# Gate and up weights in 4 MB units, and a regrouped first and last expert

## The chip, the cores and the metric

The kernel runs on one core of a Trainium2 chip. The metric is the device time of one execution in microseconds; the time given is the median of several runs. The inputs are float32.

## The reference

One encoder layer over 256 tokens of 1024 channels: a Fourier mixer and a windowed attention side by side, their output projection added to x, and then a mixture of experts. The last part has nearly all of the weights: 32 experts with 2048 x 1024 (gate and up) and 1024 x 1024 (down) float32 weights each, which is 12 MB an expert.

```python
x = x + mix @ w_out[l]
h2 = rmsnorm(x, norm2[l]).reshape(b * s, d)
# moe_ffn: top 4 of 32 experts per token
gates = jax.nn.softmax(top_vals, axis=-1)
gu = xb @ w_gate_up[e] + b_gate_up[e]
g = jnp.minimum(gu[:, ::2], SWIGLU_LIMIT)
up = jnp.clip(gu[:, 1::2], -SWIGLU_LIMIT, SWIGLU_LIMIT)
act = g * jax.nn.sigmoid(g * SWIGLU_ALPHA) * (up + 1.0)
y = act @ w_down[e] + b_down[e]      # weighted by the gate, summed over a token's experts
```

## The kernel before

SyncE streams the weights of every expert through SBUF: gate and up as four 2 MB units, each 128 partitions by 16 KB (two rows of the matrix), in a ring of two experts, and down as two 2 MB units. For each expert TensorE picks up to 64 tokens with a one-hot product, multiplies them with gate and up, transposes the result, multiplies with down and adds the product into four PSUM banks through a second one-hot product. SyncE issues the load of a unit when TensorE has released its buffer (`gu_used`, `dn_used`), so the order of the loads is the order in which TensorE finishes. The dense part of the layer comes first, while the loads of the first two experts are issued between its stages. The last expert has its last units split, so that TensorE can begin on a part; the residual x2 is added to the four PSUM banks during the first expert.

Of the kernel before, what the change touches and what calls it, by code (L numbers as in the profile page):

```python
# [33 lines left out]
P = 128  # L34
# [22 lines left out]
LAST_DN = 4  # L57
MIXED = E // 4
# [56 lines left out]
def hybrid_layer(nc, x, norm1, w_in, q_norm, k_norm, sinks, rel_bias, w_fourier, g_fourier_out, g_attn_out,  # L115
# [8 lines left out]
    gu = [sb(f"gu{q}", [UNIT], F32, 16 * q) for q in range(GU_RING)]  # L124
# [9 lines left out]
    ch_w = sb("ch_w", [G, 2, FC], F32, 53.0625)  # L134
# [27 lines left out]
    x_sb = sb("x_sb", [NT, D], F32, 185.5)  # L162
# [21 lines left out]
    rows2_sb = sb("rows2_sb", [2 * P], F32, 62.0625)  # L184
# [35 lines left out]
    x_in = [sem(f"x_in{h}") for h in range(2)]  # L220
    win_in = [sem(f"win_in{k}") for k in range(KD)]
    winf_in = sem("winf_in")
    woutf_in, wouta_in, bias_out, toep_in, late_in = (sem(n) for n in ("woutf_in", "wouta_in", "bias_out", "toep_in", "late_in"))
    gu_in = [sem(f"gu_in{i}") for i in range(GU_RING)]
# [15 lines left out]
    last_gu_in, last_dn_in = sem("last_gu_in"), sem("last_rows_of_dn_in")  # L240
    dn_half_used, dn_half_in = sem("dn_half_used"), sem("dn_half_in")
    last_y = [sem(f"last_y{h}") for h in range(2)]
# [21 lines left out]

    block = nc.Block()
# [4 lines left out]
    def _(sp):  # L270
        def load_x(h):
            for t in range(NT):
                sp.dma_start(x_sb[:, t, h * HALF:(h + 1) * HALF], x[0, t * P:(t + 1) * P, h * HALF:(h + 1) * HALF]).then_inc(x_in[h], 16)

        load_x(0)
        w_in_v = w_in[0].rearrange("(k p) n -> p k n", p=P)
        for k in range(KD):
            sp.dma_start(w_in_sb[:, k, FW:INW], w_in_v[:, k, FW:INW]).then_inc(win_in[k], 16)
            if k == 2:
                sp.wait_ge(x_in[0], 16 * NT)  # L280
                load_x(1)
# [18 lines left out]
        sp.dma_start(w_router_sb[:, :, :].rearrange("p (k r) n -> p k (r n)", r=2), w_router[0].rearrange("(k p r) n -> p k (r n)", p=P, r=2)).then_inc(late_in, 16)  # L300
# [14 lines left out]
        load_gu(sp, 1, 0, GU_UNITS)  # L315
        sp.wait_ge(s["pv_ps"], 2)
# [17 lines left out]

        def first_dn():
# [10 lines left out]
        last_pair = load_count(sp, 0)  # L346
        next_gu(0, 0)
# [3 lines left out]
        with sp.Fori(1, MIXED) as g:  # L351
            for p in range(2):
                next_gu(g, p)
                next_dn(g, p)
        sp.wait_ge(s["bgu_ps"], 1)
        sp.dma_start(b_down_sb[0:E, :], b_down[0]).then_inc(bdown_in, 16)
        for p in range(2):
            next_gu(MIXED, p, range(2 - p))
            next_dn(MIXED, p)
            next_gu(MIXED, p, range(2 - p, GU_UNITS))  # L360
        last_but_one = load_count(sp, 1)
        with sp.Fori(MIXED + 1, last_but_one) as g:
            for p in range(2):
                next_dn(g, p)
                next_gu(g, p)
# [3 lines left out]
        next_gu(last_but_one, 1, range(GU_UNITS - 1))  # L369

        sp.wait_ge(gu_used, 2 * GU_UNITS * last_but_one + 2 * GU_UNITS)
        for a, done in enumerate((last_gu_in, gu_in[GU_RING - 1])):
            sp.dma_start(gu[GU_RING - 1][:, :].rearrange("p (r n) -> p r n", r=2)[:, :, a * D:(a + 1) * D],
                         w_gu_v[E - 1, GU_UNITS - 1].rearrange("p (r n) -> p r n", r=2)[:, :, a * D:(a + 1) * D]).then_inc(done, 16)
        for q in range(LAST_DN):
            sp.wait_ge(gu_used, 2 * GU_UNITS * last_pair + (q + 1))
            if q < LAST_DN - 1:
                sp.dma_start(gu[q][:, 0:2 * D], w_dn_v[E - 1, q // 2][:, q % 2 * 2 * D:(q % 2 + 1) * 2 * D]).then_inc(gu_in[q], 16)
                continue
            sp.dma_start(gu[q][:, 0:D], w_dn_v[E - 1, 1][:, 2 * D:3 * D]).then_inc(gu_in[q], 16)  # L380
            sp.dma_start(gu[q][:, D:2 * D], w_dn_v[E - 1, 1][:, 3 * D:4 * D]).then_inc(last_dn_in, 16)
# [79 lines left out]
    def _(a):  # L461
# [4 lines left out]
        a.dma_start(rows_sb[0:KD, :], norm1.rearrange("l (a p) -> (l a) p", p=P)).then_inc(norm_in, 16)  # L466
        a.dma_start(rows_sb[COL_F:COL_A, :], g_fourier_out.rearrange("l (a p) -> (l a) p", p=P)).then_inc(rows_in, 16)
# [4 lines left out]
        a.dma_start(rows2_sb[0:KD // 2, :], norm2.rearrange("l (q n) -> (l q) n", n=2 * P)).then_inc(rows_in, 16)  # L472

        for h in range(2):
            a.wait_ge(x_in[h], 16 * NT)
# [48 lines left out]
        def second_norm(t, halves, dst):  # L524
# [4 lines left out]
            nc.scalar.activation(junk2[:, lo:hi], x_sb[:, t, lo:hi], ACT.Square, accum_out=dst).then_inc(s["sq_done"], 1)  # L529
# [19 lines left out]
        exps_of_logits(1)  # L549
        a.wait_ge(s["bgu_ps"], 1)  # L550
        for j in range(2):
            copy(b_gu[:, j, :].rearrange("p (c m) -> p m c", m=4),
                 bank[3][:, 2 * P * j:2 * P * (j + 1)].rearrange("p (m c) -> p m c", m=4)).then_inc(s["bgu_sb"], 1)

        def iteration(g, p, last=False):
# [7 lines left out]
            copy(gu_sb[:, 0, :], bank[0][:, :]).then_inc(gu_copied, 1)  # L563
            a.wait_ge(gu_used, 2 * GU_UNITS * g + GU_UNITS * (p + 1))
            copy(gu_sb[:, 1, :], bank[1][:, :]).then_inc(gu_copied, 1)
            for half in range(2):
                a.wait_ge(gate_ready, 2 * i + (half + 1))
                nc.scalar.activation(half_sig[:, half, :], gate_c[:, half, :], ACT.Tanh, scale=ALPHA / 2).then_inc(sig_ready, 1)  # L568
# [30 lines left out]
    def _(v):  # L599
# [115 lines left out]
        def fourier_rows(t):  # L715
            for h in range(2):
                v.wait_ge(s["projf_ps"], 2 * t + h + 1)
                xs = x_sb[:, t, h * HALF:(h + 1) * HALF]
                nc.vector.scalar_tensor_tensor(out=xs, in0=bank[4 + 2 * t + h][:, :], scalar=rstdf[:, t:t + 1], in1=xs,
# [24 lines left out]
        def second_rows(t, halves):  # L744

            for h in halves:
                v.wait_ge(s["rstd_ready"], 4 + 2 * t)
                v.wait_ge(s["proj_ps"], 2 * t + h + 1)
                xs = x_sb[:, t, h * 512:(h + 1) * 512]
                nc.vector.scalar_tensor_tensor(out=xs, in0=bank[4 + 2 * t + h][:, :], scalar=rstda[:, t:t + 1], in1=xs,  # L750
# [151 lines left out]
    def _(pe):  # L902
# [6 lines left out]
        for n in range(2):  # L909
            unread(4 * P)  # L910
# [4 lines left out]
        def columns():  # L915
# [3 lines left out]
            for r in range(2):  # L919
                tr(bank[2][:, COL_2:NCOLS].rearrange("p (q r) -> p r q", r=2)[:, r], rows2_sb[0:KD // 2, :].rearrange("q (p r) -> q r p", r=2)[:, r],  # L920
                   c("ident", KD // 2)[:, 0:KD // 2])
# [28 lines left out]
        pe.wait_ge(x_in[0], 16 * NT)  # L950
        x_chunk(0)
        for k in range(KD):
# [4 lines left out]
            if k == 0:  # L957
                unread(2 * P)
# [160 lines left out]

        def begin_sums(t, h):  # L1120
# [13 lines left out]
        def bias_columns():  # L1134

            pe.wait_ge(rows_copied, 1)
            pe.wait_ge(bgu_in, 16)
            by_part = b_gu_rows[0:2 * E, :].rearrange("q (p m j) -> q j m p", m=4, j=2)
            for j in range(2):
                for m in range(4):  # L1140
                    at = (4 * j + m % 2 * 2 + m // 2) * 2 * E
                    ins = tr(bank[3][:, at:at + 2 * E], by_part[:, j, m], c("ident", 2 * E)[:, 0:2 * E])
# [17 lines left out]
        begin_sums(0, 0)  # L1160
        begin_sums(0, 1)
# [26 lines left out]
        def gate_up(g, p, first, units=range(GU_UNITS)):  # L1188
# [8 lines left out]
            for k in units:  # L1197
                if first and k < GU_UNITS // 2:
# [14 lines left out]
        def last_unit(g, p):  # L1213

            slot = GU_RING - 1
            by_part = gu[slot][:, :].rearrange("q (r a m h c) -> q r a h m c", r=2, a=2, h=2, c=4)
            for a in range(2):
                if a == 0:
                    pe.wait_ge(last_gu_in, 16)
                else:  # L1220
                    pe.wait_ge(gu_in[slot], 16 * g + 16)
                for r in range(2):
                    for n in range(2):
                        ins = mm(bank[a][SLOTS * n:SLOTS * (n + 1), :].rearrange("q (m c) -> q m c", c=4), xe[:, 2 * GU_UNITS - 2 + r, p, :],
                                 by_part[:, r, a, n], start=False, stop=r == 1)
                    if a == 1 and r == 0:
                        turn(2 * g + p, 0)
                ins.then_inc(gu_half if a == 0 else gu_used, 1)

        def scatter_rows(i, tiles=range(NT)):  # L1230
# [3 lines left out]
            for t in tiles:  # L1234
                for h in range(2):
                    ins = mm(acc(t, h)[:, :], scatter[SLOTS * h:SLOTS * (h + 1), t * P:(t + 1) * P], y_sb[SLOTS * h:SLOTS * (h + 1), :],  # L1236
                             start=False, stop=False, skip_group_check=True)
# [28 lines left out]
        def last_down(g, p):  # L1266

            to = (bank[3], bank[0])
            for q in range(LAST_DN):
                pe.wait_ge(act_ready, 4 * g + (2 * p + q // 2 + 1))  # L1270
                pe.wait_ge(gu_in[q], 16 * g + 32)
                for r in range(2):
                    if q == LAST_DN - 1 and r == 1:
                        pe.wait_ge(last_dn_in, 16)
                    for n in range(2):
                        ins = mm(to[n][SLOTS * n:SLOTS * (n + 1), :], ae[:, q // 2, r, q % 2, :], gu[q][:, r * D + n * HALF:r * D + (n + 1) * HALF],  # L1276
# [103 lines left out]
```

## Time and profile before

| | |
|---|---|
| time, median of 3 runs | 1021.81 us (1020.49 to 1022.02) |
| profiled execution, its own time | 1020.74 us |
| profiled execution, its span | 1018.7 us |
| TensorE matmul busy | 972.9 us (96%) |
| HBM read | 416.52 MB, mean 410 GB/s |
| chain that ended last | PE 61%, DMA 35% |
| TensorE waited for down weights (L1260) | 21.0 us, 12 times |
| TensorE waited for gate and up weights (L1207) | 17.1 us, 20 times |

The span is cut into 40 slices of 25.5 us in this strip of the page, where a digit is a share in tenths and the last line is the rate of all transfers:

```profile
DMA  8995999999999999999999999999999999999996
GB/s 316 277 429 193 388 427 420 429 426 430 427 428 431 427 428 430 426 431 428 427 431 425 421 421 428 430 427 427 429 427 428 430 428 428 428 430 428 428 424 270
```

The busy time of TensorE is that of matmuls whose ends are modelled, so it tells less than the waits do. The chain is followed back from the last instruction: each piece is what the next one waited for.

### The profile page before, as it was taken

How to read it: one execution, taken by the hardware profiler on the slowest of the kernel's cores; microseconds unless marked ns; L12 is line 12 of the kernel's file. 1: busy time of each engine (PE TensorE's matmuls, PEld its weight loads, DVE VectorE, ACT ScalarE, POOL GpSimd, SP SyncE). 2: the span in 40 equal slices, each digit the busy share in tenths (PEclk: the TensorE clock that was granted, in tenths of full speed). 3: DMA queues.
4: the chain of work that ended last, by engine and by line, in shares of the span. 5: the costliest groups of instructions: out<-in, count | busy, mean ns of one | idle time of the engine just before them, and what ended most of it. 6: DMA issues, size and time to landing. Idle time of an engine off the chain costs nothing.

```text
span 1018.7 us, 12239 instructions
## 1 busy us (share of the span) xinstructions
PE 972.9 (96%) x4610; PEld 415.3 (41%) x4610; DVE 207.2 (20%) x503; ACT 124.7 (12%) x269; POOL 100.1 (10%) x184
## 2 busy tenths in 40 slices
PE   9999999999999898998989899999999999898997
PEld 5755534343434343443434343343434343332432
DVE  1484321121212121101212111101212121101212
ACT  1052010101111111100110111101111101100111
POOL 0100101010101010010101001010101010010000
PEclk9999999999999899999999999999999999999999
DMA  8995999999999999999999999999999999999996
GB/s 316 277 429 193 388 427 420 429 426 430 427 428 431 427 428 430 426 431 428 427 431 425 421 421 428 430 427 427 429 427 428 430 428 428 428 430 428 428 424 270
DMA packets 36085, 417.83 MB, mean 410 GB/s; under 512 B 4588, under 2 KB 6268, under 8 KB 11364
## 3 DMA queue, kind: packets, MB, share of 16 engines
q1 hardware_dynamic: 35728, 417.25, 97.8%
q10 hardware_dynamic: 340, 0.34, 0.1%
q8 instruction: 12, 0.20, 0.1%
q14 instruction: 5, 0.04, 0.0%
HBM read 416.52 MB, written 1.06 MB: 410 GB/s over the span
## 4 chain that ended last, share of the span: by engine, by line
PE 61%; DMA 35%; SPq 1%; DVE 1%; issue 1%; POOL 0%; ACT 0%; DVEq 0%
PE bank L1207 22%; DMA gu<-in_w_gate_up_dram 18%; DMA dn<-in_w_down_dram 17%; PE bank L1260 16%; PE bank L1173 5%; PE bank L1236 4%; PE bank L1045 3%; PE bank L1247 3%; PE bank L964 1%; PE bank L1276 1%; PE bank L965 1%; PE bank L988 1%; SPq L251 1%; DMA w_in_sb<-in_w_in_dram 1%; PE bank L1294 0%
## 5 line engine op out<-in xcount | busy, mean ns | idle before, releaser
L1207 PE MATMUL bank<-gu,xe 128*64 128x512 f32 x2032 | 445.9, 593 | 17.1 <-DMA gu<-in_w_gate_up_dram 17.1
L1207 PEld LDWEIGHTS bank<-gu,xe 128*64 128x64 f32 x2032 | 151.0, 137 | 304.9 <-issue 273.1
L1260 PE MATMUL bank<-dn,ae 128*64 128x512 f32 x992 | 229.0, 613 | 21.3 <-DMA dn<-in_w_down_dram 21.0
L857 DVE TENSOR_TENSOR guf<-bank,b_gu 128x512 f32<-128x512 f32 x64 | 44.0, 687 | 697.3 <-PE bank L1247 697.3
L1260 PEld LDWEIGHTS bank<-dn,ae 128*64 128x64 f32 x992 | 71.1, 140 | 157.5 <-issue 140.2
L463 ACT ACTIVATE gu_sb<-bank 128x512 f32<-128x512 f32 x64 | 38.2, 597 | 417.8 <-PE bank L1207 401.1
L419 POOL COPY pick_now<-picks 128x4 f32 (+2 forms) x47 | 8.8, 187 | 775.2 <-PE bank L1294 762.6
L1236 PE MATMUL bank<-y_sb,scatter 64*128 64x512 f32 x248 | 70.0, 641 | 0.0
L1173 PEld LDWEIGHTS bank<-hot,x_sb 128*128 128x128 f32 x480 | 57.7, 196 | 11.4 <-issue 11.4
L1173 PE MATMUL bank<-hot,x_sb 128*128 128x128 f32 x480 | 60.5, 285 | 0.0
L1247 PEld LDWEIGHTS bank<-const,gu_sb 128*128 128x128 f32 x256 | 35.7, 209 | 48.8 <-ACT gu_sb L463 25.9
L437 POOL TENSOR_SCALAR hot_gate<-const,pick_now 128x128 f32<-128x128 f32 x64 | 50.5, 797 | 6.7 <-POOL pick_now L419 6.7
L463 ACT ACTIVATE y_sb<-bank 128x512 f32<-128x512 f32 (+1 forms) x32 | 19.1, 597 | 234.6 <-PE bank L1260 229.2
L1247 PE MATMUL bank<-const,gu_sb 128*128 128x128 f32 x256 | 47.7, 309 | 0.0
L568 ACT ACTIVATE half_sig<-gate_c 128x256 f32<-128x256 f32 x64 | 26.7, 417 | 93.5 <-DVE gate_c L859 93.5
L429 POOL TENSOR_SCALAR hot<-const,pick_now,small 128x64 f32<-128x64 f32 x60 | 33.6, 578 | 3.1 <-POOL pick_now L419 3.1
L870 DVE SCALAR_TENSOR_TENSOR ae<-half_sig,prod 128x256 f32<-128x256 f32 x64 | 29.2, 457 | 2.7 <-ACT half_sig L568 0.3
L1045 PE MATMUL bank<-w_out_sb,mix_t 128*128 128x512 f32 x64 | 28.8, 596 | 0.0
L863 DVE SCALAR_TENSOR_TENSOR prod<-up_c,gate_c 128x256 f32<-128x256 f32 x64 | 27.2, 425 | 2.5
L798 DVE TENSOR_TENSOR xe<-bank,cols 128x512 f32<-128x512 f32 x30 | 20.7, 691 | 25.7 <-PE bank L1173 25.7
L1236 PEld LDWEIGHTS bank<-y_sb,scatter 64*128 64x128 f32 x248 | 18.7, 184 | 8.9 <-issue 1.6
L859 DVE TENSOR_SCALAR gate_c<-guf 128x256 f32<-128x256 f32 x64 | 18.8, 294 | 2.2
(161 smaller groups left out, 342.1 us busy)
## 6 DMA issues: line engine op xcount, KB each, us to landing
gu<-in_w_gate_up_dram SPq DMA_DIRECT2D x127, 2048.0 KB, 26.9
dn<-in_w_down_dram SPq DMA_DIRECT2D x61, 2048.0 KB, 20.6
w_in_sb<-in_w_in_dram SPq DMA_DIRECT2D x8, 384.0 KB, 7.6
gu<-in_w_down_dram SPq DMA_DIRECT2D x3, 1024.0 KB, 30.8
w_in_sb<-in_w_in_dram SPq DMA_DIRECT2D x8, 256.0 KB, 7.8
w_out_sb<-in_w_out_dram SPq DMA_DIRECT2D x1, 2048.0 KB, 13.2
w_out_sb<-in_w_out_dram SPq DMA_DIRECT2D x2, 1024.0 KB, 13.3
dn<-in_w_down_dram SPq DMA_DIRECT2D x2, 1024.0 KB, 7.5
```

The lines of the kernel that those rows point to most:

```text
L429: last = nc.gpsimd.tensor_scalar(hot[:, t, n * SLOTS:(n + 1) * SLOTS], iota[:, 0:SLOTS], pick_now[:, n, t:t + 1], rstd2[:, t:t + 1], ALU.i ...
L437: last = nc.gpsimd.tensor_scalar(hot_gate[:, t, :], iota, pick_now[:, 2, t:t + 1], pick_now[:, 2, NT + t:NT + t + 1], ALU.is_equal, ALU.mult)
L463: return nc.scalar.activation(dst, src, ACT.Copy, **k)
L857: nc.vector.tensor_tensor(guf[:, :].rearrange("p (j c s) -> p j c s", j=2, c=4), T, bias, ALU.add).then_inc(turned_read, 1)
L863: nc.vector.scalar_tensor_tensor(out=prod[:, a, :], in0=up_c[:, :], scalar=1.0, in1=gate_c[:, a, :], op0=ALU.add, op1=ALU.mult).then_inc(m ...
L870: nc.vector.scalar_tensor_tensor(out=ae[:, a, :, :, :].rearrange("p j h s -> p (j h s)"), in0=half_sig[:, a, :], scalar=1.0, in1=prod[:, a ...
L1045: ins = mm(bank[4 + 2 * t + h][:, :], mix_t[:, k, t * P:(t + 1) * P], w_out_sb[:, k, h * 512:(h + 1) * 512], start=k == ks[0], stop=k == k ...
L1173: ins = mm(bank[banks[b]][:, k * SLOTS2:(k + 1) * SLOTS2], chunk(t, 4 * b + k), hot[:, t, :], start=t == 0, stop=t == NT - 1)
L1207: ins = mm(bank[n // 2][SLOTS * (n % 2):SLOTS * (n % 2 + 1), :].rearrange("q (m c) -> q m c", c=4), xe[:, 2 * k + r, p, :], by_part[:, r, ...
L1236: ins = mm(acc(t, h)[:, :], scatter[SLOTS * h:SLOTS * (h + 1), t * P:(t + 1) * P], y_sb[SLOTS * h:SLOTS * (h + 1), :], start=False, stop=F ...
L1247: ins = tr(bank[2 - a][:, at:at + P], by_part[:, j, r], ident)
L1260: ins = mm(bank[3][SLOTS * n:SLOTS * (n + 1), :], ae[:, u, r % 2, r // 2, :], dn[u][:, r * D + n * HALF:r * D + (n + 1) * HALF], start=u = ...
```

## The change

Gate and up are seen as two units of 4 MB, 128 partitions by 32 KB (four rows of the matrix). In the loops one transfer fills such a unit; at the first and the last experts it is still filled in two halves of 2 MB. The order of the channels inside a unit follows from this, so x2 gets a tile of its own that holds the channels in the order in which the picks read them, and norm2 and the router's weights are laid out by fours as well. x is loaded to where a part of the gate and up ring lies, so the last 2 MB of expert 0 are loaded after x has been read. Three of the four PSUM banks get their x2 late, after the middle loop. At the first expert the transposes of the gate and up biases stand ahead of the gate and up products, and the first unit is released in halves. At the last expert the last two gate and up units come as four column halves of 1 MB, and the last piece of down in two column halves. One quarter of x is loaded on ScalarE's queue.

```diff
     k_t = sb("k_t", [SEQ], F32, 48)
     u_t = sb("u_t", [G, SEQ + 1], F32, 49)
...
-    w_gu_v = w_gate_up[0].rearrange("e (k p r) n -> e k p (r n)", p=P, r=2)
+    w_gu_v = w_gate_up[0].rearrange("e (u p r) n -> e u p (r n)", p=P, r=4)
     w_dn_v = w_down[0].rearrange("e (u p r) n -> e u p (r n)", p=P, r=4)
 
-    def load_gu(sp, e, k, slot):
-        sp.dma_start(gu[slot][:, :], w_gu_v[bass.ds(e, 1), k].rearrange("a p n -> (a p) n")).then_inc(gu_in[slot], 16)
+    def load_gu(sp, e, k, part):
+
+        done = gu_in if k % 2 else gu_first
+        rows = w_gu_v[bass.ds(e, 1), k // 2].rearrange("a p n -> (a p) n")
+        sp.dma_start(gu[part][:, :], rows[:, k % 2 * UNIT:(k % 2 + 1) * UNIT]).then_inc(done[part // 2], 16)
+
+    def load_gu_unit(sp, e, u, slot):
+        sp.dma_start(gu_slot[slot][:, :], w_gu_v[bass.ds(e, 1), u].rearrange("a p n -> (a p) n")).then_inc(gu_in[slot], 16)
...
+    def x2_rows(t, h):
+
+        return x2[:, t, h * HALF:(h + 1) * HALF].rearrange("n (r p) -> n p r", r=4)
+
...
-        load_x(0)
+        sp.dma_start(x_sb[:, 0, 0:HALF], x[0, 0:P, 0:HALF]).then_inc(x_in[0], 16)
...
-        sp.wait_ge(s["pq_ps"], 2)
-        for k in range(2, GU_UNITS):
-            load_gu(sp, 0, k, k)
+        load_gu(sp, 0, 2, 2)
         sp.wait_ge(s["four_ps"], 2)
         sp.dma_start(b_gu_rows[0:2 * E, :], b_gate_up[0].rearrange("e (a n) -> (e a) n", a=2)).then_inc(bgu_in, 16)
         sp.wait_ge(s["projf_ps"], 2 * NT)
         load_gu(sp, 1, 0, GU_UNITS)
+        sp.wait_ge(s["xf_done"], 2 * NT)
+        load_gu(sp, 0, 3, 3)
         sp.wait_ge(s["pv_ps"], 2)
         load_gu(sp, 1, 2, GU_UNITS + 2)
...
+        def next_units(g, p):
+
+            for u in range(GU_UNITS // 2):
+                sp.wait_ge(gu_used, 2 * GU_UNITS * g + (GU_UNITS * p + 2 * u + 2))
+                load_gu_unit(sp, (2 * g + (p + 2)) % E, u, 2 * p + u)
+
+        def first_gu():
+
+            sp.wait_ge(gu_row_used, 1)
+            sp.dma_start(gu[0][:, 0:2 * D], w_gu_v[2, 0][:, 0:2 * D]).then_inc(gu_row_in, 16)
+            sp.wait_ge(gu_used, 1)
+            sp.dma_start(gu[0][:, 2 * D:4 * D], w_gu_v[2, 0][:, 2 * D:4 * D]).then_inc(gu_first[0], 16)
...
         sp.wait_ge(s["trips_ready"], 1)
-        last_pair = load_count(sp, 0)
-        next_gu(0, 0)
+        first_gu()
+        next_gu(0, 0, range(1, GU_UNITS))
         first_dn()
         next_gu(0, 1)
...
             for p in range(2):
-                next_gu(g, p)
+                next_units(g, p)
...
+        next_gu(last_but_one, 1, range(GU_UNITS // 2))
+
+        for a in range(2):
+            for k in range(GU_UNITS // 2, GU_UNITS):
+                sp.wait_ge(gu_used, 2 * GU_UNITS * last_but_one + (GU_UNITS + k + 1))
+                sp.dma_start(gu[GU_UNITS + k][:, :].rearrange("p (r n) -> p r n", r=2)[:, :, a * D:(a + 1) * D],
+                             w_gu_v[E - 1, 1].rearrange("p (r n) -> p r n", r=4)[:, 2 * k - 4:2 * k - 2, a * D:(a + 1) * D]).then_inc(last_gu_in[2 * a + k - GU_UNITS // 2], 16)
...
+
+            for n, done in enumerate((last_dn_in[q], last_half_in)):
+                sp.dma_start(gu[q][:, 0:2 * D].rearrange("p (r n) -> p r n", r=2)[:, :, n * HALF:(n + 1) * HALF],
+                             w_dn_v[E - 1, 1][:, 2 * D:4 * D].rearrange("p (r n) -> p r n", r=2)[:, :, n * HALF:(n + 1) * HALF]).then_inc(done, 16)
...
+        a.dma_start(x_sb[:, 1, 0:HALF], x[0, P:SEQ, 0:HALF]).then_inc(x_in_t1, 16)
...
-                nc.vector.scalar_tensor_tensor(out=xs, in0=bank[4 + 2 * t + h][:, :], scalar=rstdf[:, t:t + 1], in1=xs,
+                nc.vector.scalar_tensor_tensor(out=x2_rows(t, h), in0=bank[4 + 2 * t + h][:, :].rearrange("n (p r) -> n p r", r=4), scalar=rstdf[:, t:t + 1],
+                                               in1=x_sb[:, t, h * HALF:(h + 1) * HALF].rearrange("n (p r) -> n p r", r=4),
                                                op0=ALU.mult, op1=ALU.add).then_inc(s["xf_done"], 1)
...
-            return x_sb[:, t, :].rearrange("n (q p r) -> n q r p", p=P, r=2)[:, k // 2, k % 2]
+            return x2[:, t, k * P:(k + 1) * P]
...
         def begin_sums(t, h):
 
             pe.wait_ge(s["x2_done"], 2 * t + h + 1)
-            mm(acc(t, h)[:, :], ident, x_sb[:, t, h * HALF:(h + 1) * HALF], start=True, stop=False, skip_group_check=True)
+            mm(acc(t, h)[:, :].rearrange("n (p r) -> n r p", r=4), ident, x2[:, t, h * HALF:(h + 1) * HALF].rearrange("n (r p) -> n r p", r=4),
+               start=(t, h) not in begun, stop=False, skip_group_check=True)
+            begun.add((t, h))
+
+        def fill():
+
+            pe.wait_ge(s["x2_done"], 2 * NT)
+            mm(acc(1, 1)[:, :], ident, x2[:, 1, HALF:D], start=True, stop=True, skip_group_check=True)
...
-        begin_sums(0, 0)
-        begin_sums(0, 1)
+        bias_columns()
+        fill()
...
+                if first and k == 0:
+                    pe.wait_ge(s["bgu_sb"], 2)
...
-                slot = GU_UNITS * p + k
-                pe.wait_ge(gu_in[slot], 16 * g + 16)
-                by_part = gu[slot][:, :].rearrange("q (r a m h c) -> q r a h m c", r=2, a=2, h=2, c=4)
+                slot = 2 * p + k // 2
+                if k % 2 == 0 and parts:
+                    pe.wait_ge(gu_first[slot], 16 * parts)
+                else:
+                    pe.wait_ge(gu_in[slot], 16 * g + 16)
...
+                    if first and k == 0 and r == 0:
+                        ins.then_inc(gu_row_used, 1)
...
+                for k in range(GU_UNITS // 2, GU_UNITS):
+                    by_part = gu[GU_UNITS + k][:, :].rearrange("q (r a m h c) -> q r a h m c", r=2, a=2, h=2, c=4)
+                    pe.wait_ge(last_gu_in[2 * a + k - GU_UNITS // 2], 16)
+                    for r in range(2):
+                        for n in range(2):
+                            ins = mm(bank[a][SLOTS * n:SLOTS * (n + 1), :].rearrange("q (m c) -> q m c", c=4), xe[:, 2 * k + r, p, :],
+                                     by_part[:, r, a, n], start=False, stop=k == GU_UNITS - 1 and r == 1)
+                    if a == 1:
+                        ins.then_inc(gu_used, 1)
+                    elif k == GU_UNITS - 1:
+                        ins.then_inc(gu_half, 1)
+                    else:
+                        scatter_rows(i - 1, range(1, 2)).then_inc(scattered, 1)
+                    if a == 1 and k == GU_UNITS // 2:
+                        turn(i, 0)
...
-                gate_up(g, p, first, range(2))
+                gate_up(g, p, first, parts, range(2))
                 scatter_rows(i - 1, range(1))
-                gate_up(g, p, first, range(2, GU_UNITS - 1))
-                last_unit(g, p)
+                last_units(g, p)
...
-                gate_up(g, p, first, range(2, 3))
-                bias_columns()
-                gate_up(g, p, first, range(3, GU_UNITS))
...
-                scatter_rows(i - 1, range(1, 2)).then_inc(scattered, 1)
+                gates_by_slot(i)
...
             if first:
-                begin_sums(1, 0)
-                begin_sums(1, 1)
+                begin_sums(0, 0)
+                fill()
...
-        iteration(0, 0, first=True)
+        iteration(0, 0, 1, first=True)
         last_pair = load_count(pe, 0)
-        iteration(0, 1)
-        with pe.Fori(1, MIXED + 2) as g:
+        iteration(0, 1, 1)
+        pe.wait_ge(gu_row_in, 16)
+        for p in range(2):
+            iteration(1, p, 2)
+        with pe.Fori(2, MIXED + 1) as g:
             for p in range(2):
                 iteration(g, p)
+        for p in range(2):
+            iteration(MIXED + 1, p, 3)
         add_biases()
+        for t, h in ((0, 1), (1, 0), (1, 1)):
+            begin_sums(t, h)
```

## Rows read from the trace of the kernel before

**Rows 1.** Windows of all engines: us, busy and instructions, clock, DMA share, GB/s.
```profile
96.00:100.00 4.00, 4.00 (x14) 1.98 (x12) 1.30 (x3) 0.72 (x2) 0.54 (x1) 1.00 0.00 0
...
108.00:112.00 4.00, 4.00 (x20) 1.29 (x18) 2.92 (x22) 0.00 (x0) 0.37 (x2) 1.00 0.78 332
112.00:116.00 4.00, 4.00 (x24) 1.97 (x21) 0.00 (x0) 0.00 (x0) 1.39 (x2) 1.00 0.96 299
...
750.00:900.00 150.00, 139.88 (x682) 55.53 (x680) 24.32 (x56) 14.82 (x30) 15.87 (x30) 1.00 1.01 429
```

**Rows 2.** Chain of waits, first expert: start us, us, what.
```profile
120.49 1.02 PE bank L1142 x8
```

**Rows 3.** Chain of waits, last expert.
```profile
994.59 3.65 PE bank L1207 x16
...
1004.46 7.03 PE bank L1276 x31
...
1012.15 2.00 PE bank L1286 x7
```

More of the change, by code:

```diff
@@ L57 @@
 LAST_DN = 4
+GU_SLOTS = GU_RING // 2
 MIXED = E // 4
@@ L121, in sb @@
         return nc.alloc_sbuf_tensor_at(name, [P, *shape], dt, offset=base + int(at * KB))
-    gu = [sb(f"gu{q}", [UNIT], F32, 16 * q) for q in range(GU_RING)]
+    gu_slot = [sb(f"gu_slot{q}", [2 * UNIT], F32, 32 * q) for q in range(GU_SLOTS)]
+    gu = [gu_slot[q // 2][:, q % 2 * UNIT:(q % 2 + 1) * UNIT] for q in range(GU_RING)]
     dn = [sb(f"dn{q}", [UNIT], F32, 128 + 16 * q) for q in range(DN_UNITS)]
@@ L161, in hybrid_layer @@
     ae = sb("ae", [2, 2, 2, SLOTS], F32, 181.5)
-    x_sb = sb("x_sb", [NT, D], F32, 185.5)
+    x_sb = sb("x_sb", [NT, D], F32, 56)
+    x2 = sb("x2", [NT, D], F32, 185.5)
     gu_sb = sb("gu_sb", [2, HALF], F32, 169.5)
@@ L220, in hybrid_layer @@
     x_in = [sem(f"x_in{h}") for h in range(2)]
+    x_in_t1 = sem("x_in_t1")
     win_in = [sem(f"win_in{k}") for k in range(KD)]
@@ L223, in hybrid_layer @@
     woutf_in, wouta_in, bias_out, toep_in, late_in = (sem(n) for n in ("woutf_in", "wouta_in", "bias_out", "toep_in", "late_in"))
-    gu_in = [sem(f"gu_in{i}") for i in range(GU_RING)]
+    gu_first = [sem(f"gu_first{i}") for i in range(GU_SLOTS)]
+    gu_in = [sem(f"gu_in{i}") for i in range(GU_SLOTS)]
+    last_dn_in = [sem(f"last_dn_in{q}") for q in range(LAST_DN)]
     dn_in = [sem(f"dn_in{i}") for i in range(DN_UNITS)]
@@ L239, in hybrid_layer @@
     hot_ready, scat_ps, scat_sb, pool_step, moe_step, scattered, pool_turn = (sem(n) for n in ("hot_ready", "scat_ps", "scat_sb", "pool_step", "moe_step", "scattered", "pool_turn"))
-    last_gu_in, last_dn_in = sem("last_gu_in"), sem("last_rows_of_dn_in")
+    last_gu_in = [sem(f"last_gu_in{n}") for n in range(4)]
+    last_half_in = sem("last_half_in")
     dn_half_used, dn_half_in = sem("dn_half_used"), sem("dn_half_in")
+    gu_row_used, gu_row_in = sem("gu_row_used"), sem("gu_row_in")
     last_y = [sem(f"last_y{h}") for h in range(2)]
@@ L279, in _ @@
             if k == 2:
-                sp.wait_ge(x_in[0], 16 * NT)
-                load_x(1)
+                sp.wait_ge(x_in[0], 16)
+                for t in range(NT):
+                    sp.dma_start(x_sb[:, t, HALF:D], x[0, t * P:(t + 1) * P, HALF:D]).then_inc(x_in[1], 16)
             if k == 3:
@@ L360, in _ @@
             next_gu(MIXED, p, range(2 - p, GU_UNITS))
+        last_pair = load_count(sp, 0)
         last_but_one = load_count(sp, 1)
@@ L364, in _ @@
                 next_dn(g, p)
-                next_gu(g, p)
+                next_units(g, p)
         next_dn(last_but_one, 0)
@@ L471, in _ @@
             a.dma_start(rows_sb[at:at + 1, :].rearrange("p (i d) -> p i d", d=HD), v.unsqueeze(1).broadcast_to([1, P // HD, HD])).then_inc(rows_in, 16)
-        a.dma_start(rows2_sb[0:KD // 2, :], norm2.rearrange("l (q n) -> (l q) n", n=2 * P)).then_inc(rows_in, 16)
-        for h in range(2):
-            a.wait_ge(x_in[h], 16 * NT)
+        a.dma_start(rows2_sb[0:KD // 4, :], norm2.rearrange("l (q n) -> (l q) n", n=4 * P)).then_inc(rows_in, 16)
+        a.wait_ge(x_in[0], 16)
+        a.wait_ge(x_in_t1, 16)
+        a.wait_ge(x_in[1], 16 * NT)
         for t in range(NT):
@@ L552, in _, with sigmoid @@
             copy(b_gu[:, j, :].rearrange("p (c m) -> p m c", m=4),
-                 bank[3][:, 2 * P * j:2 * P * (j + 1)].rearrange("p (m c) -> p m c", m=4)).then_inc(s["bgu_sb"], 1)
+                 bank[1][:, 2 * P * j:2 * P * (j + 1)].rearrange("p (m c) -> p m c", m=4)).then_inc(s["bgu_sb"], 1)
+        exps_of_logits(1)
+        def sigmoid(i, half):
+            a.wait_ge(gate_ready, 2 * i + (half + 1))
+            nc.scalar.activation(half_sig[:, half, :], gate_c[:, half, :], ACT.Tanh, scale=ALPHA / 2).then_inc(sig_ready, 1)
         def iteration(g, p, last=False):
@@ L563, in iteration @@
             copy(gu_sb[:, 0, :], bank[0][:, :]).then_inc(gu_copied, 1)
+            if last:
+                sigmoid(i, 0)
             a.wait_ge(gu_used, 2 * GU_UNITS * g + GU_UNITS * (p + 1))
             copy(gu_sb[:, 1, :], bank[1][:, :]).then_inc(gu_copied, 1)
-            for half in range(2):
-                a.wait_ge(gate_ready, 2 * i + (half + 1))
-                nc.scalar.activation(half_sig[:, half, :], gate_c[:, half, :], ACT.Tanh, scale=ALPHA / 2).then_inc(sig_ready, 1)
+            if not last:
+                sigmoid(i, 0)
+            sigmoid(i, 1)
             a.wait_ge(scat_ps, i + 1)
@@ L907, in unread @@
             mm(bank[7][:, 0:n], picks[:, 0:P // 4, :].rearrange("p a n -> p (a n)"), picks[:, 0:n // 4, :].rearrange("p a n -> p (a n)"), start=True, stop=True)
-        for n in range(2):
-            unread(4 * P)
+        unread(4 * P)
+        unread(3 * P)
         pe.wait_ge(ident_in, 16)
@@ L918, in columns @@
             tr(bank[2][:, 0:COL_2], rows_sb[0:COL_2, :], c("ident", COL_2)[:, 0:COL_2])
-            for r in range(2):
-                tr(bank[2][:, COL_2:NCOLS].rearrange("p (q r) -> p r q", r=2)[:, r], rows2_sb[0:KD // 2, :].rearrange("q (p r) -> q r p", r=2)[:, r],
-                   c("ident", KD // 2)[:, 0:KD // 2])
+            for r in range(4):
+                tr(bank[2][:, COL_2:NCOLS].rearrange("p (q r) -> p r q", r=4)[:, r], rows2_sb[0:KD // 4, :].rearrange("q (p r) -> q r p", r=4)[:, r],
+                   c("ident", KD // 4)[:, 0:KD // 4])
         def x_chunk(k):
@@ L948, in scores @@
             ins.then_inc(s["score_ps"], 1)
-        pe.wait_ge(x_in[0], 16 * NT)
+        pe.wait_ge(x_in[0], 16)
+        pe.wait_ge(x_in_t1, 16)
         x_chunk(0)
@@ L957, in _ @@
             if k == 0:
-                unread(2 * P)
+                unread(P)
             pe.wait_ge(win_in[k], 16)
@@ L1186, in _, with gate_up @@
         first_pick(bank[3], 2).then_inc(s["first_ps"], 1)
-        def gate_up(g, p, first, units=range(GU_UNITS)):
+        def gate_up(g, p, first, parts, units=range(GU_UNITS)):
             i = 2 * g + p
@@ L1210, in gate_up, with last_units @@
                             ins.then_inc(gu_half, 1)
+                    if first and k == 0 and r == 0:
+                        ins.then_inc(gu_row_used, 1)
                 ins.then_inc(gu_used, 1)
-        def last_unit(g, p):
-            slot = GU_RING - 1
-            by_part = gu[slot][:, :].rearrange("q (r a m h c) -> q r a h m c", r=2, a=2, h=2, c=4)
+        def last_units(g, p):
+            i = 2 * g + p
             for a in range(2):
[L1218 to L1228, printed above, removed]
+                for k in range(GU_UNITS // 2, GU_UNITS):
[13 more added lines that the diff above has]
+                        turn(i, 0)
         def scatter_rows(i, tiles=range(NT)):
@@ L1236, in scatter_rows @@
                     ins = mm(acc(t, h)[:, :], scatter[SLOTS * h:SLOTS * (h + 1), t * P:(t + 1) * P], y_sb[SLOTS * h:SLOTS * (h + 1), :],
-                             start=False, stop=False, skip_group_check=True)
+                             start=(t, h) not in begun, stop=False, skip_group_check=True)
+                    begun.add((t, h))
             return ins
@@ L1270, in last_down @@
                 pe.wait_ge(act_ready, 4 * g + (2 * p + q // 2 + 1))
[L1271 to L1276, printed above, removed]
-                                 start=q == 0 and r == 0, stop=q == LAST_DN - 1 and r == 1)
-                        if q == LAST_DN - 1 and r == 1:
-                            ins.then_inc(last_y[n], 1)
+                pe.wait_ge(last_dn_in[q], 16)
+                by_columns = q == LAST_DN - 1
+                for r, n in ((r, n) for n in range(2) for r in range(2)) if by_columns else ((r, n) for r in range(2) for n in range(2)):
+                    if by_columns and n == 1 and r == 0:
+                        pe.wait_ge(last_half_in, 16)
+                    ins = mm(to[n][SLOTS * n:SLOTS * (n + 1), :], ae[:, q // 2, r, q % 2, :], gu[q][:, r * D + n * HALF:r * D + (n + 1) * HALF],
+                             start=q == 0 and r == 0, stop=by_columns and r == 1)
+                    if by_columns and r == 1:
+                        ins.then_inc(last_y[n], 1)
         def last_scatter(i):
@@ L1295, in gates_by_slot, with iteration @@
             ins.then_inc(scat_ps, 1)
-        def iteration(g, p, first=False, more=True):
+        def iteration(g, p, parts=0, first=False, more=True):
             i = 2 * g + p
@@ L1301, in iteration @@
             if last:
-                gate_up(g, p, first, range(2))
+                gate_up(g, p, first, parts, range(2))
                 scatter_rows(i - 1, range(1))
-                gate_up(g, p, first, range(2, GU_UNITS - 1))
-                last_unit(g, p)
+                last_units(g, p)
             elif first:
-                gate_up(g, p, first, range(2))
+                gate_up(g, p, first, parts, range(2))
                 pe.wait_ge(s["first_sb"], 2)
@@ L1311, in iteration @@
                 first_pick(bank[2], 6).then_inc(rows_ps, 1)
-                gate_up(g, p, first, range(2, 3))
-                bias_columns()
-                gate_up(g, p, first, range(3, GU_UNITS))
+                gate_up(g, p, first, parts, range(2, 3))
+                gate_up(g, p, first, parts, range(3, GU_UNITS))
                 gates_columns()
             else:
-                gate_up(g, p, first)
+                gate_up(g, p, first, parts)
             if last:
-                scatter_rows(i - 1, range(1, 2)).then_inc(scattered, 1)
+                gates_by_slot(i)
                 turn(i, 1)
@@ L1335, in iteration @@
                 pe.wait_ge(rows_copied, 2 * g + 3)
-            gates_by_slot(i)
+            if not last:
+                gates_by_slot(i)
             if more:
@@ L1351, in _ @@
                 iteration(g, p)
-        iteration(last_pair, 0)
-        iteration(last_pair, 1, more=False)
+        iteration(last_pair, 0, 4)
+        iteration(last_pair, 1, 4, more=False)
         last_scatter(2 * last_pair + 1)
```

32 lines of the change are left out of this document (11 added, 21 removed).

## The prediction

> The kernel is bound by the transfers from the first expert to nearly the end. Between 750 and 900 us the queues are full and move 429 GB/s [rows 1]; TensorE does an expert in less time than its 12 MB take and waits for weights. The change moves the same bytes, so in this stretch only the rate could change, and no row shows that 16 KB rows cost the engines anything; I take it as unchanged. Coarser releases should not starve the queue: the loads are issued some 20 us ahead of their landing. What counts is when the full stream begins and what follows its end.
>
> The beginning: all buffers are full before the first expert starts, and the transfers stand still. The stream restarts when TensorE releases the first unit, about 3.5 us after its first product at 107.8; the windows at 108 and 112 us move 332 and 299 GB/s in place of 429, together some 2.1 us of lost transfer [rows 1]. Release of the half unit comes 1.8 us earlier and should save 1.5 of it. The 2 MB that now wait for x fall into time in which the transfers stood at 0 anyway [rows 1]. The bias transposes, 1.02 us [rows 2], leave the first expert's chain and take the place of x2 additions of the same length. The earlier start of the input loads gives 0.3 us.
>
> The end: from 994.59 us TensorE works without a wait: 3.65 us for a unit, later 7.03 us of down, then the last scatter of 2.00 us [rows 3]. At 429 GB/s the 6 MB still to come (14.7 us) end near 1009.2, but TensorE is 1.4 us behind it, and copy and scatter come after. Column halves let it start on the last units a transfer earlier, and let half of the scatter overlap: about 2.3 us.
>
> Sum: 1.5 + 0.3 + 2.3 = 4.1 us, so 1017.7 us, with 1013 to 1021.5.
>
> The strongest way to the other side is that the 32 KB rows or the single 4 MB transfers run at a slightly lower rate: 1% of the 800 us of full stream would cost 8 us and end near 1026 us. Chances: faster 0.77, same 0.14, slower 0.09.

## The result

The changed kernel took 1027.12 us, the median of 7 runs (1023.54 to 1027.54), against 1021.02 us for the kernel before (7 runs, 1020.27 to 1022.02). The ratio is 1.0051 with a 95% interval of 1.0038 to 1.0064: the change made it slower by half a per cent. The profiled execution took 1023.54 us, with a span of 1021.4 us against 1018.7 us before, so the trace shows 2.7 us of the loss. One more run took 1023.75 us, and the other five, which have no trace, took 1026.35 to 1027.54 us. The median lies among these five, 6.1 us above the kernel before, while the ratio, with its interval, stands for 5.2 us; below, differences are given by the ratios too.

These rows of the chain of waits of the changed kernel, over its first 130 us, answer to [rows 2] (start us, us, what):

```profile
1.79 6.08 DMA x_sb<-in_x_dram
8.00 1.09 PE bank L968 x4
...
9.52 1.94 PE bank L1006 x2
...
45.72 6.91 PE bank L1030 x32
...
106.80 1.02 PE bank L1193 x8
107.83 1.90 PE bank L1174 x2
...
113.22 7.02 PE bank L1263 x32
```

The same rows of the kernel before:

```profile
7.33 1.12 PE bank L964 x2
...
41.98 6.91 PE bank L988 x32
...
102.90 1.80 PE bank L1123 x4
...
107.81 7.02 PE bank L1207 x32
```

The first gate and up product (L1263) starts at 113.22 us, where it started at 107.81 us before: 5.4 us later. Most of it, 3.7 us, is there at 45.72 us already, when the attention scores begin (41.98 us before, L988). It begins in the first row: TensorE waits until 7.9 us for a quarter of x, whose transposes began at 5.28 us before, and then the first two projection products take 1.94 us, where the first two took 1.12 us before (L964) and two such products take 0.86 us a little later.

The windows answer to [rows 1] (us, busy and instructions by engine, clock, DMA share, GB/s; the engines are TensorE's products, TensorE's weight loads, VectorE, ScalarE and GpSimd, and a clock of 1.00 is full speed):

```profile
100.00:104.00 4.00, 3.64 (x14) 1.73 (x12) 1.96 (x2) 1.05 (x3) 0.30 (x1) 1.00 0.00 0
...
108.00:112.00 4.00, 4.00 (x17) 2.96 (x17) 1.46 (x7) 1.07 (x3) 0.00 (x0) 0.59 0.95 406
112.00:116.00 4.00, 4.00 (x25) 2.09 (x26) 2.86 (x19) 0.00 (x0) 0.00 (x0) 1.00 0.63 266
116.00:120.00 4.00, 4.00 (x20) 1.15 (x16) 0.64 (x5) 0.00 (x0) 1.77 (x3) 1.00 0.96 346
...
750.00:900.00 150.00, 139.80 (x688) 56.46 (x686) 28.25 (x66) 15.94 (x33) 14.84 (x28) 1.00 1.01 432
```

The restart of the stream, which cost the windows at 108 and 112 us before, now costs those at 112 and 116 us. From 108 to 112 us the granted clock of TensorE is 0.59, so for most of that time the engine has the lower of its two levels, 1.2 GHz; in the same work, from 104 to 108 us, it was 1.00 before. Once the queues are full, 432 GB/s flow in this window in place of 429; over the whole stretch from 150 to 900 us it is 429 in place of 428. The window of the kernel before in which the same products run:

```profile
104.00:108.00 4.00, 3.98 (x28) 3.28 (x28) 2.11 (x10) 0.23 (x1) 0.00 (x0) 1.00 1.00 430
```

The chain at the end answers to [rows 3]:

```profile
942.22 7.09 PE bank L1263 x32
...
999.24 3.58 PE bank L1280 x16
...
1006.82 7.03 PE bank L1338 x31
...
1014.51 2.00 PE bank L1348 x7
```

From 942.22 us on TensorE's products have no wait for a transfer. The last down product takes 7.03 us and the last scatter 2.00 us, as before: neither was shortened.

### The profile page after: what moved, and what is told of

It reads as the page before. It is cut to its first block, busy times and chain, and to the rows that moved or that the text cites. A ratio compares the mean times of both kernels' runs of the same rounds, so it can differ in the third digit from the quotient of the medians.

```text
span 1021.4 us, 12038 instructions
## 1 busy us (share of the span) xinstructions
PE 973.4 (95%) x4616; PEld 416.4 (41%) x4616; DVE 209.9 (21%) x503; ACT 124.9 (12%) x269; POOL 100.5 (10%) x184
## 4 chain that ended last, share of the span: by engine, by line
PE 69%; DMA 28%; DVE 1%; SPq 0%; issue 0%; ACT 0%; POOL 0%; ACTq 0%; DVEq 0%
PE bank L1263 26%; PE bank L1322 17%; DMA dn<-in_w_down_dram 14%; DMA gu_slot<-in_w_gate_up_dram 13%; PE bank L1224 6%; PE bank L1297 4%; PE bank L1309 3%; PE bank L1087 3%; PE bank L1006 1%; PE bank L1007 1%; PE bank L1280 1%; PE bank L1338 1%; PE bank L1030 1%; DMA x_sb<-in_x_dram 1%; PE bank L1356 1%; PE bank L1167 0%
## 5 line engine op out<-in xcount | busy, mean ns | idle before, releaser
L1263 PE MATMUL bank<-gu_slot,xe 128*64 128x512 f32 x2016 | 440.2, 593 | 15.2 <-DMA gu_slot<-in_w_gate_up_dram 15.2
L1263 PEld LDWEIGHTS bank<-gu_slot,xe 128*64 128x64 f32 x2016 | 151.2, 137 | 297.8 <-issue 280.8
L1224 PEld LDWEIGHTS bank<-hot,x 128*128 128x128 f32 x480 | 54.7, 192 | 11.4 <-issue 11.4
L1224 PE MATMUL bank<-hot,x 128*128 128x128 f32 x480 | 57.6, 278 | 0.0
```

Source lines behind the costliest of these rows:

```text
L1224: ins = mm(bank[banks[b]][:, k * SLOTS2:(k + 1) * SLOTS2], chunk(t, 4 * b + k), hot[:, t, :], start=t == 0, stop=t == NT - 1)
```

## The experiments

All times are medians, and all ratios are to the kernel before, timed on the same chip beside them; 0.001 of a ratio is 1.0 us. Theory A puts the loss into the start, theory B into the large transfers.

### x back on one queue

The changed kernel, with the quarter of x and the lengths of the filling matmuls as before:

```diff
-        sp.dma_start(x_sb[:, 0, 0:HALF], x[0, 0:P, 0:HALF]).then_inc(x_in[0], 16)
+        for t in range(NT):
+            sp.dma_start(x_sb[:, t, 0:HALF], x[0, t * P:(t + 1) * P, 0:HALF]).then_inc(x_in[0], 16)
...
-        a.dma_start(x_sb[:, 1, 0:HALF], x[0, P:SEQ, 0:HALF]).then_inc(x_in_t1, 16)
...
-        unread(3 * P)
+        unread(4 * P)
...
-                unread(P)
+                unread(2 * P)
```

> The changed kernel with one thing undone: the first quarter of x of the second 128 tokens is loaded on SyncE's queue again, behind the quarter of the first, and the filling matmuls that go with it have their old lengths. Theory A (the start): in the trace of the changed kernel the first transposes of x wait 2.87 us for that quarter and the first projection then runs at half the clock, so the attention scores begin at 45.7 us in place of 42.0; the whole stream of weights then starts later. A expects the scores at 42 us again and the kernel some 3.7 us or more faster than the changed one, at 1020 to 1023.5 us. Theory B (the stream): the 4 MB transfers are what costs; then the time stays at 1026 to 1027.5 us.

Measured: 1022.59 us (10 runs, 1019.87 to 1026.39), ratio 1.0015 (1.0002 to 1.0028) where the changed kernel has 1.0051 (1.0038 to 1.0064). By the ratios that is 3.7 us less, by the medians 4.5 us. Its chain:

```profile
1.64 5.39 DMA w_in_sb<-in_w_in_dram
7.07 1.13 PE bank L1004 x2
...
42.07 6.91 PE bank L1028 x32
...
103.16 1.02 PE bank L1191 x8
104.18 1.34 PE bank L1172 x2
...
110.64 7.53 PE bank L1261 x32
...
939.89 8.78 PE bank L1261 x32
```

The scores begin at 42.07 us again, and the chain starts from the first weights, no longer from x. The first expert still comes 2.8 us later than at 107.81 us. One window of that stretch shows why:

```profile
104.00:110.00 6.00, 6.00 (x26) 5.21 (x26) 2.21 (x10) 1.21 (x3) 0.00 (x0) 0.57 1.01 434
```

The clock is at 0.57, again right behind the eight bias transposes (L1191). It is low once more in the last row of the chain, where 32 gate and up products take 8.78 us and not 7.09 us. Theory A holds for the first part; theory B would have left the time at 1026 us or more.

### The bias transposes back as well

On top of that, the bias transposes stand behind the third gate and up unit again, and the two pairs of x2 additions where they were, so the three additions behind the middle loop go as well:

```diff
-        bias_columns()
-        fill()
+        begin_sums(0, 0)
+        begin_sums(0, 1)
         rank(1)
...
-                if first and k == 0:
-                    pe.wait_ge(s["bgu_sb"], 2)
...
                 gate_up(g, p, first, parts, range(2, 3))
+                bias_columns()
...
-                begin_sums(0, 0)
-                fill()
+                begin_sums(1, 0)
+                begin_sums(1, 1)
...
-        for t, h in ((0, 1), (1, 0), (1, 1)):
-            begin_sums(t, h)
```

> As the run with x back on SyncE's queue, and the bias transposes and two of the additions of x2 are back at their old places as well: the first gate and up product no longer waits for them. In the trace of the changed kernel the stretch from the router to the first product grew by 1.5 us (106.8 to 113.2 against 102.9 to 107.8), with the clock at half for a part of it. Theory A expects the first product near 108.2 us and 1 to 2 us less than with x back alone, so 1018 to 1022 us. Theory B expects no more than 0.5 us from it.

Measured: 1021.38 us (10 runs, 1020.05 to 1022.54), ratio 1.0003 (0.9994 to 1.0013): no different from the kernel before. The chain and the window:

```profile
42.15 6.91 PE bank L1027 x32
...
103.24 1.80 PE bank L1164 x4
...
108.07 7.02 PE bank L1258 x32
```

```profile
104.00:110.00 6.00, 5.98 (x37) 3.95 (x37) 3.95 (x25) 0.23 (x1) 0.00 (x0) 1.00 0.99 421
```

The first product is back at 108.07 us and the clock at 1.00. Both moves together hold nearly the whole of the measured loss: from 1.0051 to 1.0003, 4.9 us of 5.2 us, and the two intervals are far apart. The share of the second move is less sure. It is 1.2 us, but the intervals with and without it overlap, so theory B's 0.5 us is not excluded. Nor do the traces carry all of it: the first product came 2.57 us later with the transposes in front, the last wait for gate and up ended 0.93 us later (939.89 us for 938.95 us), and the low clock at 939.89 us, far from the transposes, took another 1.69 us; the spans are 2.3 us apart.

### The queue for x alone

The kernel before, with the quarter of x on ScalarE's queue (and its shorter filling matmuls), nothing else:

```diff
-        load_x(0)
+        sp.dma_start(x_sb[:, 0, 0:HALF], x[0, 0:P, 0:HALF]).then_inc(x_in[0], 16)
...
+        a.dma_start(x_sb[:, 1, 0:HALF], x[0, P:SEQ, 0:HALF]).then_inc(x_in_t1, 16)
```

> The kernel before with one thing of the change alone: the first quarter of x of the second 128 tokens on ScalarE's queue, with the shorter filling matmuls. Theory A expects 3 to 6 us more than the kernel before, at 1024 to 1027 us, with the scores near 45.7 us. Theory B expects no change, 1020 to 1022 us.

Measured: 1024.86 us (6 runs, 1024.14 to 1025.51), ratio 1.0034 (1.0022 to 1.0047). The chain starts as in the changed kernel:

```profile
1.80 6.59 DMA x_sb<-in_x_dram
8.52 1.09 PE bank L930 x4
...
10.04 1.94 PE bank L968 x2
...
45.77 6.91 PE bank L992 x32
...
111.59 7.02 PE bank L1211 x32
```

Scores and first product are each 3.8 us later than before, and the time is 3.8 us more (3.5 us by the ratio). A delay of the first 10 us goes through to the end undiminished. The edit shortens the filling matmuls too; the run doesn't tell their share from that of the queue.

### Units of 2 MB in the middle loops

The changed kernel, with two 2 MB transfers in place of one of 4 MB:

```diff
-                next_units(g, p)
+                next_gu(g, p)
...
-                if k % 2 == 0 and parts:
-                    pe.wait_ge(gu_first[slot], 16 * parts)
+                if k % 2 == 0:
+                    pe.wait_ge(gu_first[slot], 16 * g + 16)
```

> The changed kernel with one thing undone: in the two middle loops a 4 MB unit is again filled by two transfers of 2 MB with 16 KB rows, issued and waited for one by one; the layout and all else stay. Theory A (the start costs, the large transfers help): in the traces the full stream moves 0.3% more with them, so this run is 1 to 4 us slower than the changed kernel, at 1028 to 1031 us. Theory B (the 4 MB transfers cost): it is faster, at 1019 to 1024 us.

Measured: 1029.09 us (4 runs, 1025.76 to 1029.59), ratio 1.0069 (1.0045 to 1.0093), 2.0 us more than with 4 MB, though the two intervals overlap. Theory B falls: it wanted 1024 us or less. The start is the changed kernel's, with the first product at 113.97 us. In the window that had 432 GB/s it has 429 again:

```profile
113.97 7.02 PE bank L1263 x32
```

```profile
750.00:900.00 150.00, 143.21 (x706) 57.13 (x704) 28.37 (x66) 17.13 (x35) 13.76 (x26) 1.00 1.01 429
```

The same edit was then made where the start does not disturb, on the kernel with x and the bias transposes back. Theory C, which comes up here, says that the 4 MB units cost at the end what they gain:

> The kernel with x and the bias transposes back at their old places, and the middle loops with 2 MB transfers of 16 KB rows in place of 4 MB. What is left of the change is the layout by fours, the tile of x2, the first unit released in halves and the split end. If the 4 MB transfers gain by their rate on balance, as 1029.1 against 1027.1 us said of the changed kernel, this takes 1022.5 to 1024 us. If they only help by the late start of the changed kernel, or Theory C holds and they cost at the end what they gain, it stays at 1020.5 to 1021.8 us.

Measured: 1022.94 us (9 runs, 1022.13 to 1024.17), ratio 1.0026 (1.0016 to 1.0036). Against 1.0003 with 4 MB the large transfers are worth 0.0023, some 2.3 us, and the intervals don't touch. And what is left of the change, the layout, the first unit in halves, the split end, costs 2.1 us of its own by the medians and 2.7 us by the ratio. Three windows of this run show where to look:

```profile
108.00:130.00 22.00, 21.68 (x112) 9.65 (x112) 8.44 (x45) 2.70 (x6) 5.06 (x10) 1.00 0.98 375
...
108.00:150.00 42.00, 41.68 (x203) 16.28 (x202) 9.50 (x47) 4.66 (x10) 6.41 (x11) 1.00 0.99 393
...
1008.00:1012.00 4.00, 4.00 (x20) 1.45 (x18) 0.81 (x2) 0.45 (x2) 0.00 (x0) 1.00 0.31 118
```

Before they had 388, 404 and 11 GB/s. From 108 to 150 us the 11 GB/s less make 0.46 MB, or 1.1 us: the stretch in which the half unit was to help moves less, and the last weights land later. The line of the kernel before:

```profile
108.00:150.00 42.00, 41.67 (x203) 16.41 (x200) 9.33 (x47) 4.89 (x10) 6.38 (x11) 1.00 0.98 404
```

Some rows of its chain:

```profile
108.14 7.02 PE bank L1258 x32
...
991.34 3.65 PE bank L1258 x16
...
1006.56 7.03 PE bank L1333 x31
```

TensorE's last wait now ends at 991.34 us, with one unit more still ahead of it than at 994.59 us in [rows 3]. It starts down at 1006.56 us, which was 1004.46 us. The split pieces are all there when it comes to them.

This run and the one that took 1029.09 us differ in the moves at the start alone (x, the bias transposes and the x2 additions that make room for them), with 2 MB transfers in both. They repeat the main result: 1.0026 (1.0016 to 1.0036) against 1.0069 (1.0045 to 1.0093). In their traces the first product comes 5.8 us apart (108.14 and 113.97 us) and the spans are 5.9 us apart (1020.8 and 1026.7 us), so here the whole delay arrives at the end.

### One expert near the end in smaller units

The kernel with x and the bias transposes back took 1021.38 us in spite of its faster stream. In its trace TensorE's last gate and up wait ends with a whole unit of 7.09 us to do, and behind the last byte something lags:

```profile
938.95 7.09 PE bank L1258 x32
...
1003.54 3.58 PE bank L1333 x16
1007.14 4.41 PE bank L1333 x16
```

```profile
1007.00:1008.00 1.00, 0.99 (x6) 0.40 (x6) 0.00 (x0) 0.00 (x0) 0.00 (x0) 1.00 0.06 25
1008.00:1009.00 1.00, 1.00 (x7) 0.43 (x4) 0.00 (x0) 0.00 (x0) 0.00 (x0) 1.00 0.07 27
```

A share of 0.06 and 25 to 27 GB/s fits one of the 16 DMA engines, as 429 / 16 is 27: the others seem to be done, and the last piece of down is complete only when that one is. The last 16 down products took 4.41 us and not 3.58 us. To tell the two apart, one expert, the third from the end, was loaded in 2 MB units:

```diff
-        with sp.Fori(MIXED + 1, last_but_one) as g:
+        with sp.Fori(MIXED + 1, last_but_two) as g:
             for p in range(2):
                 next_dn(g, p)
                 next_units(g, p)
+        next_dn(last_but_two, 0)
+        next_units(last_but_two, 0)
+        next_dn(last_but_two, 1)
+        next_gu(last_but_two, 1)
```

> The kernel with x and the bias transposes back at their old places (it took 1021.4 us, no less than the kernel before), and one thing more: the gate and up weights of the third expert from the end come in 2 MB transfers again, where all others of the middle loops stay at 4 MB. In the trace of that kernel TensorE's last wait for gate and up ends with the 4 MB unit of this expert, at 938.9 us, and it has 7.09 us of products for it to do where the kernel before had 3.65 us; after that it never waits until the last down piece. Theory C (the large unit makes TensorE late, and this eats the gain of the stream and of the split end): 1.5 to 3.4 us less, at 1018 to 1020 us. Theory D (the end is set by the last weights, whose landing is late because one of the 16 DMA engines lags, the last piece at 1009.6 us though the mean rate had fallen to a quarter at 1006): within 0.7 us of 1021.4.

Measured: 1020.19 us (12 runs, 1019.37 to 1023.07), ratio 0.9995 (0.9987 to 1.0004). That is 0.0008 below the ratio without the edit, with intervals that overlap, and lies between what C and D expected. Its chain has waits again near the end:

```profile
990.06 3.65 PE bank L1263 x16
...
1005.28 7.03 PE bank L1338 x31
```

Its start holds a surprise. The transposes are at their old place, and still the clock falls: the four products of the x2 additions take 3.18 us and not 1.80 us, right behind the router's products, and the first gate and up product comes at 109.36 us:

```profile
103.36 3.18 PE bank L1169 x4
...
109.36 7.02 PE bank L1263 x32
```

```profile
104.00:110.00 6.00, 6.00 (x32) 4.00 (x32) 2.95 (x14) 0.23 (x1) 0.00 (x0) 0.83 0.99 382
```

At the end TensorE is in time again, but gains little, since down then still starts at 1005.28 us. Which of the two limits holds the end of the kernel with 4 MB units stays open.

## Why the prediction was wrong

It forecast 1017.7 us, 4.1 us faster; the change made the kernel 6.1 us slower by the medians (1027.12 and 1021.02 us), 5.2 us by the ratio. The main cause is the start, and there above all the quarter of x that was moved to another queue: it alone cost 3.5 to 3.7 us by the ratios. Two moves, one of which the prediction counted as a gain and the other as free, delay the first expert, and as the kernel streams weights at its full rate from there to the end, there is little in which it could be made up. Between two kernels that differ in these moves and the x2 additions that go with them, with 2 MB transfers in both, the first gate and up product was 5.8 us apart (113.97 and 108.14 us) and the span 5.9 us. The one trace of the changed kernel shows less: its first product is 5.4 us late, its span 2.7 us longer. It is of one of the two executions that took less than 1024 us; the five above 1026 us have no trace.

**The earlier input loads, forecast as 0.3 us won: the step that failed first.** One quarter of x went from SyncE's queue to ScalarE's. It saved 0.4 us of issue on SyncE, but as third load of ScalarE's queue it was issued at 1.79 us and took 6.08 us to land, where the loads of x took 4.0 us (median) on SyncE's queue. TensorE waited 2.9 us for it, and came out of the wait slow: its first two projection products took 1.94 us, where they took 1.12 us before and such products take 0.86 us later on. With this move alone added to the kernel before, together with the shorter filling matmuls that belong to it, the time rose by 3.8 us, to 1024.86 us, and the attention scores began 3.8 us later; with both taken out of the changed kernel, the time fell to 1022.59 us, by 4.5 us in the medians and 3.7 us by the ratios. How much of the slow products is owed to the shorter filling no run tells. The prediction looked at the queue that was relieved and not at which load the first transposes wait for. The Trainium skill, "DMA: Bandwidth & Descriptors", section "Issuing engines are not separate DMA queues", says that loads of all engines end up on the same 16 DMA engines and that a second issuing engine only saves time on the sequencer; the trace agrees: 0.4 us of issue was saved on SyncE, and the transfer itself was no faster, with 6.08 us for 4.0 us.

**The bias transposes ahead of the first expert, forecast as neutral: failed.** They and one filling product were to take the place of x2 additions of the same length. From 106.80 us they take 2.92 us, where the additions took 1.80 us: 1.02 us for eight transposes of 64 columns, and then 1.90 us for two products of 512 columns, twice the time they need at full clock. The granted clock was 0.59 in the window from 108 to 112 us, and 0.57 from 104 to 110 us in the kernel that has the quarter of x back on SyncE's queue. TensorE had gone through 16 router products of 32 columns and the eight transposes just before. That the transposes are what loses the clock isn't shown. It fell there in all three traces with the transposes in front, but also in one of the five with them at the old place: in the kernel with x and the transposes at their old places and one late expert in 2 MB units, the x2 additions right behind the router products took 3.18 us and not 1.80 us, with a clock of 0.83 from 104 to 110 us.

With x back, and the transposes and all x2 additions put back as well, the time was 1021.38 us, 1.2 us less than with x back alone, and the first product started at 108.07 us and not at 110.64 us. But the intervals of the two ratios overlap (1.0002 to 1.0028 and 0.9994 to 1.0013), and in the traces the last wait for gate and up ended only 0.93 us later with the transposes in front. So the step failed by the 2.92 us in the trace; what it cost the kernel is about 1 us and not shown for certain.

**The first unit released in halves, forecast as 1.5 us won: failed.** The gap it aimed at was filled: with x, the transposes and the additions at their old places, the stream moved 385 and not 172 GB/s from 112 to 114 us. But from 108 to 130 us it moved 373 GB/s on average, with a DMA share of 0.99, against 388 GB/s before. From 108 to 150 us it was 394 GB/s against 404, which is 0.42 MB or 1.0 us less in all. What was gained in the gap was given back and more, at full use of the engines. What made these transfers slow is not known, and no run has the half unit alone, so part of it may be owed to the new layout.

**The split end, forecast as 2.3 us won: failed.** It assumed that TensorE would wait for the last transfers one by one, and that smaller pieces would let it begin earlier. Before, its longest wait for gate and up near the end was 1.2 us; it had 3.65 us of work for a 2 MB unit that takes 4.9 us to arrive at 429 GB/s, and was only just kept waiting. The prediction also took 14.7 us of transfers as still to come at 994.59 us, to 1009.2 us, and TensorE as 1.4 us behind them. The trace has 304 GB/s over the 17.41 us from there, 5.3 million bytes, which is 12.3 us at 429 GB/s, to 1006.9 us. TensorE, busy with down until 1011.49 us, was further behind than the prediction had it:

```profile
994.59:1012.00 17.41, 16.89 (x78) 5.86 (x78) 4.52 (x11) 2.67 (x6) 0.00 (x0) 1.00 0.74 304
```

In the changed kernel it never waited for weights after 942 us; it was the last to finish, and pieces that are there already can't be used earlier. The column halves of the last down piece brought nothing either: ScalarE's copy of the product began 7.05 us after the start of the down products before and 7.04 us in the changed kernel. 7.03 us of down, a copy of 0.6 us and 2.00 us of scatter are unchanged. No run has the split end alone, so its own cost or gain isn't measured.

**The rate of the full stream, forecast as unchanged; the rival had it 1% lower.** The rival is refuted. Between 750 and 900 us the rate was 432 GB/s for 429, between 150 and 900 us 429 for 428. A record (one row's piece of a transfer) of 32 KB takes 1.216 us (median), two of 16 KB take 2 x 0.614 = 1.228 us; over the 6,144 large records and 16 engines, 6144 x 0.012 / 16 = 4.6 us, an estimate from these medians. With x and the transposes at their old places, 2 MB transfers took 1022.94 us and 4 MB transfers 1021.38 us; by the ratios to the kernel before (1.0026 and 1.0003) that is 2.3 us. Large transfers are the one part of the change that is shown to pay, and their gain is about what the rest of the layout, the half unit and the split end cost together (1.0026, so 2.7 us, or 2.1 us by the medians).

**That coarser releases do not starve the queue: held.** In windows of 25 us the DMA share stayed at 0.99 to 1.02 from 150 to 1000 us. What they do is leave TensorE 7.09 us of work after its last wait where it had 3.65 us. With x and the transposes at their old places and one late expert loaded in 2 MB units, the time was 1020.19 us against 1021.38 us without those units, with intervals of the ratios that overlap (0.9987 to 1.0004 and 0.9994 to 1.0013), so this cost is not shown for certain.

By the ratios the parts are 3.7 us for x, 1.2 us for the bias transposes with the x2 additions, 2.7 us for the rest, less 2.3 us for the large transfers, and that makes the 5.2 us (5.3 with rounding). As each part was taken off the one before it, the sum can't fail to come out; the independent check is x alone on the kernel before, with 3.5 us. What parts the changed kernel's runs into 1023.5 to 1023.8 us and 1026.4 to 1027.5 us is open. The mean granted clock was 0.987 and 0.992 in the first two and 0.982 to 0.984 in the other five, but with x back a run at 0.982 took 1019.87 us and one at 0.981 took 1026.39 us.

## What to carry to other kernels

Before a load is moved to another queue, look at which instruction waits for it and at when the new queue comes to it; the sequencer time saved on the old queue counts only if that queue was late. Where a kernel is bound by one stream that fills the rest of its time, a microsecond ahead of the stream can be a whole microsecond of the total, as 3.8 us of delay and 3.8 us more time were here, so moves there deserve more care than a fine tuning of the end. And before the tail is split into pieces, read how long the engine behind the stream really waits for each: the split can win that wait and no more.

## What the runs showed of the hardware

- TensorE ran at half speed in the first microseconds though the page gives its clock as 1.00 there: two 512-column products took 1.94 us at 9.5 us in the changed kernel, after a wait of 2.9 us, and 1.12 us at 7.3 us in the kernel before, where the filling matmuls had left shorter gaps; later they took 0.86 us. The durations tell of it, the clock column doesn't.
- The granted clock fell to 0.57 and 0.59 in windows of 6 and 4 us in which TensorE was busy throughout, behind short products of 32 and 64 columns, and in one execution to 0.83 behind those of 32 columns alone. An engine that is never idle in such a window can still be without its clock, and the same instructions kept it in other executions.
- A DMA record of 32 KB was 12 ns shorter than two of 16 KB in the changed kernel (medians 1.216 and 0.614 us) and 8 ns in the one with its start put back (1.218 and 0.613 us), a 1% that was visible in the time of the kernel.
- At the end of the stream the 16 DMA engines do not finish together. In one trace with 4 MB units 25 to 27 GB/s, the rate of one engine, ran on for 2 us, and the last 16 products took 4.41 us and not 3.58 us. In the kernel before 176 and 45 GB/s were left in the last two microseconds.
